# Twenty instead of sixteen tokens leave the dense pass over the experts, and four dots run earlier

### What is the reference?

```python
q = (xb @ w_pq).reshape(TOKEN_BLOCK, PEER_HEADS, PEER_DKEY)
s1 = jnp.einsum('thd,kd->thk', q[..., :half], sub_k1)
s2 = jnp.einsum('thd,kd->thk', q[..., half:], sub_k2)
v1, i1 = lax.top_k(s1, PEER_TOPK)
v2, i2 = lax.top_k(s2, PEER_TOPK)
...
best, pos = lax.top_k(cand, PEER_TOPK)
eidx = jnp.take_along_axis(cidx, pos, axis=-1)
gate = jax.nn.softmax(best.astype(jnp.float32), axis=-1)
u = expert_u[eidx]
act = jax.nn.gelu(jnp.einsum('td,thkd->thk', xb, u).astype(jnp.float32), approximate=False)
vv = expert_v[eidx]
return jnp.einsum('thk,thkd->td', (gate * act).astype(xb.dtype), vv)
```

### Which lines change?

Four more tokens (MORE) are gathered: 20 tokens, 148 rows, and 172 dense columns. The four are packed as 32 picks x 4 tokens into 128 partitions, in a buffer h_more of their own; their features are turned by 16 transposes more, and their sums come back by 16 small products more. The dots' place in the order moves: one more after the tenth tile of the output projection, three among the query tiles of cross-attention, so that 25 instead of 21 have run before the last norm; the marks ROWS_AHEAD, ROWS_WEIGH and ROWS_BEFORE each move on by four. The gate maps, now 43 instead of 44, are spread over one chunk fewer (MAP_HI). The buffer that GpSimd's indirect DMAs take their descriptors from is set to 8192 bytes, to make room.

```diff
-FEW = 16
+FEW, MORE = 16, 4
+TAKEN = FEW + MORE
-DENSE = REST - FEW
+DENSE = REST - TAKEN
-MAP_LO, MAP_HI = 80, 124
+MAP_LO, MAP_HI = 80, 123
-ROWS = SLOTS + FEW
-ROWS_AHEAD = 42
-ROWS_WEIGH = 90
-ROWS_BEFORE = 113
+ROWS = SLOTS + TAKEN
+ROWS_AHEAD = 46
+ROWS_WEIGH = 94
+ROWS_BEFORE = 117
...
                 if f == 1:
                     keep_rows(3, h_few, big)
+                    keep_rows(4, h_more, big)
...
             for h in range(PH):
-                act.dma_start(chosen[FEW * h:FEW * (h + 1), :, SLOTS:ROWS], few_src[:, :, h * PK:(h + 1) * PK]).then_inc(s_few, 16)
+                act.dma_start(chosen[FEW * h:FEW * (h + 1), :, SLOTS:SLOTS + FEW], few_src[0:FEW, :, h * PK:(h + 1) * PK]).then_inc(s_few, 16)
+            for t in range(MORE):
+                for z in range(2):
+                    act.dma_start(chosen[t:P:MORE, z, SLOTS + FEW:ROWS], few_src[FEW + t:FEW + t + 1, z, :].rearrange("p (r j) -> p r j", j=MORE)).then_inc(s_few, 16)
...
-                if k < 9 or k in (13, 14):
+                if k < 10 or k in (13, 14):
                     next_row()
...
             for f in range(4):
                 keep_cross_query(THE_REST, f)
+                if f < 3:
+                    next_row()
...
             nc.vector.tensor_copy(h_few.rearrange("p (k h t) -> p k h t", k=KT, h=PH), HT_by[:, :, P:P + FEW].unsqueeze(2).broadcast_to([P, KT, PH, FEW])).then_inc(s_rep, 1)
+            nc.vector.tensor_copy(h_more.rearrange("p (k r t) -> p k r t", k=KT, t=MORE), HT_by[:, :, P + FEW:P + TAKEN].unsqueeze(2).broadcast_to([P, KT, P // MORE, MORE])).then_inc(s_rep, 1)
...
                     turn_rows(h_few, P)
+                    pe.wait_ge(s_rep, 2)
+                    pe.wait_ge(s_ht, 3)
+                    turn_rows(h_more, P)
...
-                return mm(u_out[r], WR[:, slot_of(r) * D + k * P:slot_of(r) * D + (k + 1) * P], HT[:, k * NT + P + FEW:(k + 1) * NT], start=(k == 0), stop=(k == KT - 1))
+                return mm(u_out[r], WR[:, slot_of(r) * D + k * P:slot_of(r) * D + (k + 1) * P], HT[:, k * NT + P + TAKEN:(k + 1) * NT], start=(k == 0), stop=(k == KT - 1))
...
-            pe.wait_ge(s_vsum, FEW)
+            pe.wait_ge(s_vsum, TAKEN)
             for k in range(KT):
                 mm(v_all[k][:, 0:FEW], h_few[:, k * P:(k + 1) * P], pick, start=False, stop=True)
+                mm(v_all[k][:, FEW:TAKEN], h_more[:, k * P:(k + 1) * P], pick_more, start=False, stop=True)
...
-    nc = bacc.Bacc("TRN2", target_bir_lowering=False, num_devices=1)
+    nc = bacc.Bacc("TRN2", target_bir_lowering=False, num_devices=1, dynamic_dma_scratch_size=8192)
```

More of the change, by code:

```diff
@@ L189, in build @@
         HT = region("HT", KT * NT)
-        BIG = region("BIG", NCH * DENSE + (URING + 2) * D)
+        AT_FEW = NCH * (REST - FEW)
+        BIG = region("BIG", AT_FEW + (URING + 3) * D)
         OT = BIG[:, 0:KT * NT]
@@ L292, in build @@
         C_by = C.rearrange("p (c t) -> p c t", t=DENSE)
-        h_few = BIG[:, NCH * DENSE:NCH * DENSE + D]
-        u_ring = [BIG[:, NCH * DENSE + (1 + r) * D:NCH * DENSE + (2 + r) * D] for r in range(URING)]
-        h_tok = BIG[:, NCH * DENSE + (URING + 1) * D:NCH * DENSE + (URING + 2) * D]
+        h_few = BIG[:, AT_FEW:AT_FEW + D]
+        u_ring = [BIG[:, AT_FEW + (1 + r) * D:AT_FEW + (2 + r) * D] for r in range(URING)]
+        h_tok = BIG[:, AT_FEW + (URING + 1) * D:AT_FEW + (URING + 2) * D]
+        h_more = BIG[:, AT_FEW + (URING + 2) * D:AT_FEW + (URING + 3) * D]
         v_ring = u_ring + [h_tok]
@@ L316, in build @@
         gate = [gates[:, 0:SLOTS], hole[15], hole[5][:, 0:64]]
-        few_src = HT[0:FEW, :].rearrange("p (k t) -> p k t", t=NT)[:, 14:16, 0:P]
+        few_src = HT[0:TAKEN, :].rearrange("p (k t) -> p k t", t=NT)[:, 14:16, 0:P]
         pick = VB[:, 3 * ROWS + 3 * DENSE:3 * ROWS + 3 * DENSE + FEW]
+        pick_more = VB[:, 3 * ROWS + 3 * DENSE + FEW:3 * ROWS + 3 * DENSE + TAKEN]
         exp_f = [[tk[:, 2048:2176], tk[:, 2176:2304]], [hole[0], hole[1]], [hole[3][:, 0:64], hole[4][:, 0:64]]]
@@ L432, in v_slot @@
         def v_slot(n):
-            return SLOTS + n if n < FEW else n - FEW
+            return SLOTS + n if n < TAKEN else n - TAKEN
         def chunk_wait(eng, c):
@@ L611, in _ @@
                 else:
-                    pool.wait_ge(s_few, 16 * PH)
+                    pool.wait_ge(s_few, 16 * (PH + 2 * MORE))
                 if n >= URING:
@@ L1387, in u_dot @@
                 u = u_ring[n % URING]
-                nc.vector.scalar_tensor_tensor(out=u, in0=u, scalar=1.0, in1=h_tok if n < SLOTS else h_few, op0=ALU.mult, op1=ALU.mult, accum_out=dots[:, n:n + 1]).then_inc(s_udot, 1)
+                nc.vector.scalar_tensor_tensor(out=u, in0=u, scalar=1.0, in1=h_tok if n < SLOTS else h_few if n < SLOTS + FEW else h_more, op0=ALU.mult, op1=ALU.mult, accum_out=dots[:, n:n + 1]).then_inc(s_udot, 1)
             def v_row(n):
@@ L1399, in v_row @@
                     nc.vector.scalar_tensor_tensor(out=h_few, in0=row, scalar=weight, in1=h_few, op0=ALU.mult, op1=ALU.add).then_inc(s_vsum, 1)
+                elif n == FEW:
+                    nc.vector.tensor_scalar(h_more, row, weight, None, ALU.mult).then_inc(s_vsum, 1)
+                elif n < TAKEN:
+                    nc.vector.scalar_tensor_tensor(out=h_more, in0=row, scalar=weight, in1=h_more, op0=ALU.mult, op1=ALU.add).then_inc(s_vsum, 1)
                 else:
@@ L1421, in _ @@
                         nc.vector.tensor_scalar(own_head[:, h, :], ident, is_head[:, h:h + 1], None, ALU.mult)
+                    nc.vector.tensor_reduce(pick_more, ident.rearrange("p (r t) -> p t r", t=MORE), AX_X, ALU.add)
                     link(nc.vector.tensor_reduce(pick, ident.rearrange("p (h t) -> p t h", t=FEW), AX_X, ALU.add))
@@ L1471, in _ @@
                 next_row()
-            dve.wait_ge(s_ht, 3)
+            dve.wait_ge(s_ht, 4)
             while row[0] < ROWS_BEFORE:
@@ L1477, in _ @@
                     if not later:
-                        first = slice(0, FEW)
+                        first = slice(0, TAKEN)
                         link(nc.vector.scalar_tensor_tensor(out=eidx_f[first], in0=exp_f[1][0][first], scalar=float(NKEY), in1=exp_f[1][1][first], op0=ALU.mult, op1=ALU.add))
@@ L1487, in _ @@
             dve.wait_ge(s_turn, 1)
-            dve.wait_ge(s_few, 16 * PH)
-            own = P - FEW
+            dve.wait_ge(s_few, 16 * (PH + 2 * MORE))
+            own = P - TAKEN
             for z in range(3):
-                nc.vector.tensor_copy(turned[z][:, 0:own], bank[6][:, z * P + FEW:(z + 1) * P])
+                nc.vector.tensor_copy(turned[z][:, 0:own], bank[6][:, z * P + TAKEN:(z + 1) * P])
                 nc.vector.tensor_copy(turned[z][0:64, own:DENSE], bank[7][0:64, z * 64:(z + 1) * 64])
@@ L2018, in _ @@
                     turn_rows(h_few, P)
-            pe.wait_ge(s_ht, 3)
+                    pe.wait_ge(s_rep, 2)
+                    pe.wait_ge(s_ht, 3)
+                    turn_rows(h_more, P)
+            pe.wait_ge(s_ht, 4)
             for c in range(OF_FIRST, len(GROUPS)):
@@ L2085, in dense_v @@
                         pe.wait_ge(s_dev, NCH - UB + k // 2 + 1)
-                    ins = mm(v_all[k][:, FEW:REST], WR[:, slot_of(r) * D + k * P:slot_of(r) * D + (k + 1) * P], coefs, start=(first and k % 2 == 0), stop=False)
+                    ins = mm(v_all[k][:, TAKEN:REST], WR[:, slot_of(r) * D + k * P:slot_of(r) * D + (k + 1) * P], coefs, start=(first and k % 2 == 0), stop=False)
                 ins.then_inc(s_used, 1)
@@ L2114, in _ @@
                     at = slot_of(c % WR_N) * D + k * P
-                    ins = mm(v_all[k][:, FEW:REST], WR[:, at:at + P], C[:, c * DENSE:(c + 1) * DENSE], start=False, stop=(c == NCH - 1))
+                    ins = mm(v_all[k][:, TAKEN:REST], WR[:, at:at + P], C[:, c * DENSE:(c + 1) * DENSE], start=False, stop=(c == NCH - 1))
                 ins.then_inc(s_vlast, 1)
```

### What did one profiled run look like?

How to read it: one execution, slowest core, us unless ns; L and a number is a source line. 1 busy time by engine, 2 the same in 40 slices (tenths; PEclk the granted TensorE clock), 3 DMA queues, 4 the chain that set the end, 5 groups by cost and what they waited for, 6 DMA issues and landing times.

```text
span 2202.3 us, 36988 instructions
## 1 busy us (share of the span) xinstructions
PE 2130.4 (97%) x14900; PEld 2037.0 (92%) x14900; DVE 1266.8 (58%) x2329; ACT 299.2 (14%) x951; POOL 372.1 (17%) x414
## 2 busy tenths in 40 slices
PE   8999998898899999999999999999999999999997
PEld 6799996686699989999999999999999999999996
DVE  4454447534575378688885467778544444444445
ACT  3000007412310121111111013222000000000002
POOL 0000001123111012222221122222111111111210
PEclk9999999999999999999999999999999999999998
DMA  8999997699698979999999999999999999999996
GB/s 333 405 410 416 394 367 295 243 404 409 245 355 353 366 301 364 387 417 419 422 420 422 420 417 413 413 394 420 420 422 422 422 422 422 421 422 420 420 422 247
DMA packets 126497, 853.72 MB, mean 388 GB/s; under 512 B 14560, under 2 KB 24928, under 8 KB 39488
## 3 DMA queue, kind: packets, MB, share of 16 engines
q1 hardware_dynamic: 58416, 424.43, 47.7%
q0 software_dynamic: 54128, 354.58, 39.5%
q10 hardware_dynamic: 13856, 73.41, 8.1%
HBM read 838.39 MB, written 81.05 MB: 417 GB/s over the span
## 4 chain that ended last, share of the span: by engine, by line
DMA 57%; PE 20%; DVE 13%; issue 5%; ACT 3%; POOL 1%; SPq 0%; DVEq 0%; POOLq 0%; ACTq 0%
DMA BIG<-expert_v,VB 28%; DMA BIG<-expert_u,VB 20%; PE low L1573 11%; PE big L1573 9%; DMA WR<-wall 6%; DVE BIG L1388 4%; DVE XT L1401 3%; DMA BIG<-kaT 2%; DMA BIG<-va 1%; DVE BIG L1328 1%; ACT BIG L710 1%; DVE BIG L1325 1%; DVE BIG L1332 0%; ACT BIG L722 0%; POOL BIG L601 0%
## 5 line engine op out<-in xcount | busy, mean ns | idle before, releaser
L1573 PE MATMUL low<-HT,WR 128*128 128x176 f32 (+3 forms) x6040 | 896.3, 310 | 10.6 <-DVE BIG L1023 7.1
L1573 PEld LDWEIGHTS low<-HT,WR 128*128 128x128 f32 x6040 | 883.7, 191 | 14.0 <-issue 9.3
L1401 DVE SCALAR_TENSOR_TENSOR XT<-BIG,VB,XT 128x2048 f32<-128x2048 f32 x128 | 301.0, 2351 | 341.5 <-DMA BIG<-expert_v,VB 341.4
L1573 PE MATMUL big<-BIG,WR 128*128 (+4 forms) x2952 | 451.0, 308 | 2.5 <-DMA WR<-expert_v 1.8
L1573 PEld LDWEIGHTS big<-BIG,WR 128*128 128x128 f32 x2952 | 430.5, 192 | 4.7 <-issue 3.1
L1388 DVE SCALAR_TENSOR_TENSOR BIG<-BIG 128x2048 f32<-128x2048 f32 x144 | 329.8, 2291 | 179.6 <-DMA BIG<-expert_u,VB 178.1
L1573 PE MATMUL low<-BIG,WR 128*128 (+3 forms) x2552 | 415.8, 318 | 8.4 <-DVE BIG L986 8.4
L1573 PEld LDWEIGHTS low<-BIG,WR 128*128 128x128 f32 x2552 | 395.7, 191 | 10.5 <-issue 8.4
L615 POOL DMA_INDIRECT BIG<-expert_u,VB x144 | 169.3, 1176 | 694.2 <-DVE BIG L1388 620.4
L621 POOL DMA_INDIRECT BIG<-expert_v,VB x144 | 139.6, 970 | 591.0 <-DVE XT L1401 516.1
L1573 PE MATMUL big<-BIG 128*32 128x256 f32 (+6 forms) x1122 | 120.4, 364 | 7.8 <-DMA BIG<-va 2.5
(11 more groups left out here) (258 smaller groups left out, 1295.9 us busy)
## 6 DMA issues: line engine op xcount, KB each, us to landing
WR<-uT SPq DMA_DIRECT2D x128, 1024.0 KB, 9.9
WR<-wall SPq DMA_DIRECT2D x121, 1024.0 KB, 9.3
WR<-expert_v SPq DMA_DIRECT2D x66, 1024.0 KB, 9.4
WR<-expert_v ACTq DMA_DIRECT2D x62, 1024.0 KB, 9.3
BIG<-kaT POOLq DMA_DIRECT2D x64, 384.0 KB, 12.9
BIG<-va POOLq DMA_DIRECT2D x48, 512.0 KB, 13.4
bias_scratch<-BIG ACTq DMA_DIRECT2D x1, 6128.0 KB, 167.3
WR<-bias_scratch SPq DMA_DIRECT2D x4, 1024.0 KB, 16.4
```

The lines of the kernel that those rows point to most:

```text
L1401: nc.vector.scalar_tensor_tensor(out=x_tok, in0=rows_of(row), scalar=weight, in1=x_tok, op0=ALU.mult, op1=ALU.add).then_inc(s_vsum, 1)
L1573: return nc.tensor.matmul(out, lhsT, rhs, start=start, stop=stop, skip_group_check=True)
```

### How fast was the old version?

| | before |
|---|---|
| time, median of three (us) | 2197.24 (2196.85 to 2197.28) |
| the profiled execution's own time (us) | 2204.14 |
| its span (us) | 2202.3 |
| TensorE matmul busy (us, share) | 2130.4 (97%) |
| VectorE busy (us, share) | 1266.8 (58%) |
| ScalarE busy (us, share) | 299.2 (14%) |
| GpSimd busy (us, share) | 372.1 (17%) |
| DMA moved (MB, mean GB/s) | 853.72, 388 |

### What was predicted before the run?

It took TensorE and DMA as both full over the expert tables, with the end set by expert_v gathers. 10 us of gathers, less 2 us regained, plus 1 us for moved dots gave 2197.2 + 9 = 2206 us, range 2197 to 2214.

### What happened to the run time?

Change in run time: +0.66%.

The changed kernel takes 2211.28 us (median of four, 2208.30 to 2215.79) against 2197.05 us beside it: ratio 1.0066, 95% interval 1.0045 to 1.0088, slower by 10 to 19 us. It was measured twice more beside the kernel before, with ratios 1.0049 (1.0033 to 1.0066) and 1.0068 (1.0049 to 1.0086).

What follows compares the result with a forecast made beforehand.

Steps and rivals of the forecast that it cites:

- The end follows the gathers, not TensorE: At the kernel's end: VectorE waits 341.4 us for expert_v rows, TensorE 1.8 us for a chunk; final norm starts with last row.
- TensorE gets 27.8 us back: Over the expert tables: 172 of 176 columns take 4.66 us a chunk instead of 4.77, 27.8 us over 256 chunks.
- the new instructions' cost: On TensorE: 16 turns, 16 small products and a copy cost a few microseconds, fewer than it saves.
- The four gathers of expert_u are free since they are moved ahead: Before the expert tables: four more gathers of expert_u fall where DMA has room.
- The four gathers of expert_v cost 10.0 us: In the full stretch over the tables: four more gathers, 2.49 us each at 421 GB/s, add 10.0 us.
- 2 us regained from 1337 to 1452 us, since a faster TensorE lets VectorE go on sooner: Around 1337 to 1452 us, where DMA moves only 401 GB/s: a faster TensorE lets VectorE go on sooner, regaining 2 us.
- 1 us more for the dots moved forward: Dots moved to earlier places in the kernel: they add 1 us to the forecast time.
- The way to a faster end, that TensorE and VectorE run ahead into idle DMA time: Idle DMA, 5.5 us over 115 us and more before the tables, is filled; then about 2190 us; faster 0.14.
- the sum's three terms: For the whole kernel: 10 us more of gathers, less 2 us regained, plus 1 us for the dots moved forward.

### Why was the prediction right, and where its sizes were off?

The main cause of the loss is four more gathers of expert_v, 1.05 MB each, in a stretch in which the DMA engines were already full (422 GB/s at a share of 1.01, before and after). The changed kernel without these four gathers and their four sums, all else kept, took 2203.48 us beside 2213.31 us with them and 2200.83 us for the kernel before. Its weighted rows then take 733.9 us, as before the change; with the four gathers they take 744.8 to 745.3 us. From the start of the rest's query projection to the final norm DMA moves 413 GB/s before and after, and the 10.9 us that this way takes longer are 4.5 MB at that rate, where the four gathers are 4.2 MB.

- *The end follows the gathers, not TensorE.* Right. TensorE's last dense product ends 15.5 us earlier in the profile (2183.7 to 2168.2 us), the last weighted row 4.1 us later, and the final norm starts with that row in both. With the four gathers left out, TensorE kept the narrower, faster products (2059 records in 300 us instead of 2013), and the time still did not fall below that of the kernel before.
- *TensorE gets 27.8 us back.* The rate was right: 145.7 ns a record instead of 149.0. But its end, counted from the start of the query projection, moved by 8.8 us only (1363.6 to 1354.9 us). About 5.6 us went into the turns of the four tokens and the wait for their buffer (7.4 us from the first turn to the next query tile, where it had been 1.7), about 8.5 into the block of small products and the half chunk behind it (14.6 us where these had taken 6.1). The other 5 us were not traced. The forecast had called the new instructions' cost "a few microseconds". None of it counts, since TensorE wasn't what the end waited for.
- *The four gathers of expert_u are free since they are moved ahead.* Right, as far as can be told, and the move is what makes it so. From the query projection to the first gather of expert_v the time is 625.6 us before and 625.1 after. With the four dots put back alone the kernel took 2222.91 us, 9.6 us more than the changed kernel beside it (four executions, 2219.49 to 2231.64).
- *The four gathers of expert_v cost 10.0 us.* Right in kind, a little small: 10.9 to 11.3 us in three traces, 9.8 us by the medians with and without them. Part of the difference stands at the end of the trace. Once the chunks are through, VectorE's sums come nearly back to back, and nine of them take from 2159.11 to 2183.66 us, 2.73 us a row where the bytes alone would allow 2.49, or about 2 us. That is read from the trace, and was not tested.
- *2 us regained from 1337 to 1452 us, since a faster TensorE lets VectorE go on sooner.* This step failed: DMA moves 403 GB/s there, 401 before. The traces show where most of that gap lies: the gathers of expert_v start only when all dots are done, and GpSimd waits 11.96 us for that before and 12.15 us after; in 5 us of it DMA moves 233 GB/s before (1440 to 1445 us) and 203 after (1435 to 1440 us). No run tried to shorten this wait.
- *1 us more for the dots moved forward.* Not seen: from the first gather of expert_u to the query projection it takes 193.8 us with the dots moved and 194.0 us with them back.
- *The way to a faster end, that TensorE and VectorE run ahead into idle DMA time.* Only the gathers of the four moved dots found such time (372 GB/s from the first gather of expert_u to the rest's query projection, 349 with the dots put back). Over the tables the idle time that there was stayed idle (403 and 401 GB/s from 1337 to 1452 us).

Of the sum's three terms the large one held; the two small ones, 2 us less and 1 us more, did not show, and nearly cancel. The forecast sum was 9 us; the three measurements of the changed kernel give 10.8 to 15 us by their ratios. The traces account for about 11. What makes up the rest, 0 to 4 us, stays open: it is smaller than the scatter of its executions (2206.6 to 2219.7 us). The smaller descriptor buffer is not it, since alone it left the kernel before at 2197.71 us beside 2200.83. The block of small products explains at most a little: spread out, the kernel took 2214.23 us beside 2215.39, a difference within the error.

### What carries over to other kernels?

When TensorE and DMA are both full, a trade of columns against gathers has to be priced on each by itself, and what counts is the price on the one that the end waits for: here each gather over the tables cost 2.5 to 2.8 us of a full DMA, and four columns less gave 0.11 us a chunk to an engine that the end didn't wait for. Moving transfers into a stretch where DMA has room was worth about their whole price, 9.6 us for four here; no run shows that move without the rest of the change. A small gap between the ends of two engines (4.1 us here) is a warning that relief for only one of them may bring little.

### What did the hardware show unexpectedly?

A block of 64 records of narrow products (16 and 4 columns) goes with a fall of TensorE's granted clock in all five traces that have it in one piece. In the first trace of the changed kernel the second 32 records take 6.76 us where the first take 3.63, and the next half chunk 4.47 instead of 2.50, which is the lower level, 1.2 GHz, for most of that time; the five traces give 4.21 to 4.93 us for that half chunk. With 16 records at a time between chunks the clock stayed at 1.00. A block of 32 records is a border case: in the kernel before the clock stayed at 1.00, and in the kernel before with the smaller descriptor buffer alone it fell too, with 4.19 us for the next half chunk instead of 2.55. Its busy time by stretch has the granted clock, 0.91, in the third column from the end:

```profile
2020.00:2040.00 20.00, 20.00 (x133) 20.00 (x132) 11.76 (x5) 0.00 (x0) 5.86 (x5) 0.91 1.01 419
```

The DMA rate dips behind the block of 64, to 375 to 383 GB/s in the changed kernel's three traces. The first of them shows VectorE summing four rows in a row there (9.78 us from 2016.01 us), while GpSimd's issues take up to 3.02 us; that TensorE's slower chunks let the gathers land early, and so set this off, is a reading of the trace. Spreading the products took away both the fall and the dip.

GpSimd's issue of a gather takes 0.94 us while VectorE waits, also when gathers are issued one right after another (0.94 us each at 1441.16 and 1442.41 us, with VectorE idle), but 2.16 to 3.03 us where VectorE sums rows back to back, as from 2161.73 us in the first trace of the changed kernel. In that trace all seven issues of over 2 us after 1460 us begin while a sum runs, and none of the shorter ones does. The Trainium skill, page GPSIMD Engine Reference, section 1. Specifications, says that GpSimd shares its SBUF interfaces with VectorE and that instructions with two inputs in SBUF contend with it; the sums here have two such inputs, so the trace agrees, but no run took the two apart.
